# Strassen's scheme moved from the down products to the up products of an FFN

## The chip, the cores and the metric

The kernel runs on one core of one Trainium2 chip. The metric is the time of one launch on the device in microseconds; the median of several runs counts. The engines of a core work from queues of their own and wait for one another through semaphores: TensorE (PE: matmuls and, beside them, weight loads), VectorE (DVE), ScalarE (ACT), GpSimd (POOL) and SyncE (SP, which starts the transfers).

## What is computed

One step of a streaming encoder with two layers, for 512 prompt tokens and 64 sample tokens, which share all weights (576 tokens; D = 1024, hidden width of the FFN 2816). Each layer is

```
h = x + 1/2 * SwiGLU_1(rms(x))
h = h + concat(A, B, C)(rms(h) @ w_in) @ w_out      # latent attention, window attention, a recurrence
h = h + 1/2 * SwiGLU_2(rms(h))
h = h + sigmoid(rms(h) @ ple_gate) * (p @ ple_proj)

def swiglu(u, w_up, w_down):
    gate, val = jnp.split(u @ w_up, 2, axis=-1)
    return (jax.nn.silu(gate) * val) @ w_down
```

and a norm ends it. All is float32. The change concerns the four SwiGLU steps (two in each of two layers) and the places where their input is made.

## The kernel before

Everything lies transposed: 128 features on the partitions and the 576 tokens along a row, in two halves of 288. `h` is eight such tiles. A matmul multiplies a 128x128 block of weights by one half, 128x288.

A float32 product is made of three faster ones. Each operand is split into a high part, rounded to the type the matmul reads, and a low part, which is the rest: x·w = x_hi·w_hi + x_lo·w_hi + x_hi·w_lo (`dense`, lines 1721 to 1731; the matmul is line 1730). So a tile of 128 outputs from 1024 inputs takes 8 x 3 x 2 = 48 matmuls. The gain of a norm is put into the split of x; the factor 1/rms (`r`) is a row that is multiplied in afterwards, when VectorE reads the product (`scaled`, L1041).

The weights stream in chunks of 512 KB (128x1024). SP starts a chunk's transfer into one of four places, ScalarE copies it to `w_hi` (L703, or L706 for Strassen's items), VectorE subtracts to get `w_lo` (L1013, or L1018), and TensorE uses it. There are four slots of each, and `step` makes the parts of the chunk that is three ahead of the one in use. What stands in which order is written out by hand for each engine: the code of an engine is its queue, and `ev` makes the semaphore of each kind of event.

The FFN takes its 22 pairs of column blocks (a gate block and a value block of 128 hidden columns) in the groups `FF_GROUPS` = 8, 8 and 6. For a group it makes all up products, then all down products into `h`.

- Up products are plain: two chunks of 48 matmuls for a pair. VectorE multiplies both with r, ScalarE takes silu, VectorE multiplies gate and value (L1149), and the hidden tile is split.
- Down products of the groups of eight follow Strassen's scheme with two by two blocks (`down_pair`, L1734; the matmul is L1752): two chunks give seven products of 12 matmuls for what would take 96. Of the weights, GpSimd makes four sums (`combine_weights`, L1647, 128x512 each); of the hidden tiles, it makes T1 to T4 (`combine_hidden`). VectorE adds each product into `h` (`add_product`, L1104).
- Down products of the group of six are plain.

Four chunks of weights are placed in `raw_s` for Strassen's pairs, in two sets, one for each pair in turn. An item of such a pair is one or two quarters (128x512) of the sums: three items of 128x1024 and one of 128x512. The product's places in the eight PSUM banks are used in turn.

The first up product of an FFN reads `xg_hi` and `xg_lo`, made tile by tile while the tiles of `out` (before the second FFN) or of `gate` (before the next layer's first) are computed (`xg_split` on ScalarE, `xg_rest`, L1045, on VectorE). GpSimd squares the tiles of `h` meanwhile and adds them up (L1606, L1608). At the start of the kernel the squares are added by VectorE (L1061).

TensorE waits for an item's low part and for the bank it will fill:

```
pe.wait_ge(wlo_ready.sem, wlo_ready.at(layer, n + 1, more * 4))
pe.wait_ge(drained.sem, drained.at(layer, u + 1 - slots, more * 4))
```

Of the kernel before, what the change touches and what calls it, by code (L numbers as in the profile page):

```python
# [30 lines left out]
P = 128  # L31
# [29 lines left out]
def levels_beside(at):  # L61

    if not 0 <= at < len(TAIL):
# [7 lines left out]
SPLIT = 8  # L71
OPS = 7
B11, T1, B21, B22, T3, T2, T4 = range(OPS)
PARTS = 6
PAIR_ITEMS = 4
PRODUCTS = (("P1", 0, "A11", B11, (0, 1, 2, 3)), ("P5", 0, "S1", T1, (1, 3)), ("P2", 1, "A12", B21, (0,)),
            ("P3", 1, "S4", B22, (1,)), ("P6", 2, "S2", T2, (1, 2, 3)), ("P4", 2, "A22", T4, (2,)),
            ("P7", 3, "S3", T3, (2, 3)))
OPENS = 25
GROUP_STEPS = 26  # L80


def plan():

    stored, items, uses, freed, raw = {}, {}, {}, [], {}
    at_place = [0] * 4

    def use(name):
        uses[name] = len(uses)

# [5 lines left out]
    def chunk(name, *made):  # L96
        load(name, len(stored) % RAW_SLOTS)
        items[name] = len(items)
        for m in made or (name,):
            use(m)  # L100
        freed.append(("made", len(uses)))

    def pair(f, g, q):
        for i in range(2):
            load(f"{f}.{g}.down{2 * q + i}", 2 * (q % 2) + i)
            use(f"{f}.{g}.down{2 * q + i}")
        before = PARTS * PAIR_NO[f, g, q]
        for i in range(PAIR_ITEMS):
            items[f"{f}.{g}.pair{q}.{i}"] = len(items)
            freed.append(("part", before + 2 * i + 2) if i < 3 else ("made", len(uses)))  # L110

    def ffn(f):
        for g, pairs in enumerate(FF_GROUPS):
            for q in range(2 * pairs):
                chunk(f"{f}.{g}.up{q}")
                if g == 0 and q == 1:
                    use(f"{f}.norm")
            if pairs == SPLIT:
                for q in range(KD // 2):
                    pair(f, g, q)  # L120
                continue
            for m in range(KD):
                chunk(f"{f}.{g}.down{m}")

    ffn("ffn1")
    for name in W_IN:
        if name == "spare":
            load(name, len(stored) % RAW_SLOTS)
            items[name] = len(items)
            freed.append(("made", len(uses)))  # L130
            continue
        chunk(name)
        if name == "f1":
            use("mix.norm")
        if name == "cq1":
            use("ckv.norm")
        if name == "swk":
            use("kr.sum")
        if name == "swv":
            use("cq.norm")  # L140
        if name == "g0":
            use("swv.turn")
    for m in range(KD):
        chunk(f"out{m}")
    ffn("ffn2")
    for half in range(2):
        chunk(f"proj{half}", *(f"proj{half}.{m}" for m in range(4)))
        for m in range(4):
            chunk(f"gate{4 * half + m}")
            if half == 0 and m == 0:  # L150
                use("ple.norm")
    assert len(items) % W_SLOTS == 0 and len(stored) % RAW_SLOTS == 0
    return stored, items, uses, freed, raw, at_place


PAIR_NO = {key: i for i, key in enumerate((f, g, q) for f in ("ffn1", "ffn2") for g in range(2) for q in range(KD // 2))}
DR, CH, US, FREED, RAW, AT_PLACE = plan()
N_DR, N_CH, N_PAIRS = len(DR), len(CH), len(PAIR_NO)
ITEM = {i: name for name, i in CH.items()}
PAD_US = -len(US) % 4  # L160
N_US = len(US) + PAD_US


# [74 lines left out]
def hybrid_step(nc, x_t, p_t, w_all, uq, ukv, par_d, logits_d, cos_sin, ident_d, ones_d, head_ones_d, comb_d,  # L238
# [3 lines left out]
    with ctx:  # L242
# [37 lines left out]
        sink8 = place("sink8", [P, 6])  # L280
        p_raw = place("p_raw", [P, 2, TOK])
# [5 lines left out]
        ops_lo_at = dense_at + 4 * CHUNK_W * 4  # L287
        ops_lo = place("ops_lo", [P, OPS, SPLIT // 2, HALF], F32R, at=ops_lo_at)
        ops_raw = place("ops_raw", [P, OPS, SPLIT // 2, HALF], at=ops_lo_at)
        keep = place("keep", [P, SPLIT // 2, TOK], at=ops_lo_at + OPS * (SPLIT // 2) * HALF * 4)  # L290
# [4 lines left out]
        gate = place("gate", [P, 2, TOK], at=dense_at)  # L295
        val = place("val", [P, 2, TOK], at=dense_at + 2 * T_BYTES)
        mv = [place(f"mv{i}", [P, 9, P], at=dense_at + 4 * (1 - i) * T_BYTES) for i in range(2)]
        score = place("score", [P, 2, 2, 257], at=dense_at)
        p_hi = place("p_hi", [P, 2, TOK], F32R, at=dense_at + 4 * T_BYTES)
        p_lo = place("p_lo", [P, 2, TOK], F32R, at=dense_at + 6 * T_BYTES)  # L300
# [3 lines left out]
        pp = place("pp", [P, 4, TOK], at=v_at)  # L304
# [10 lines left out]
        assert ops_lo_at + OPS * (SPLIT // 2) * HALF * 4 + (SPLIT // 2) * TOK * 4 <= top[0]  # L315

        def arena(i):
# [8 lines left out]
            m.ops_hi = place(f"ops_hi_{i}", [P, OPS, SPLIT // 2, HALF], F32R, at=hid_at)  # L326
            m.gates = place(f"gates_{i}", [P, 2, TOK], at=hid_lo_at + 6 * T_BYTES)
# [46 lines left out]
        def bank(u):  # L374
            return 2 * (u % (2 if beside_hgrn(u) else 4))

        def beside_hgrn(u):

            return US["ckv"] <= u <= US["swq2"]
# [32 lines left out]
        part_made = ev("part_made", PARTS * N_PAIRS)  # L412
        h_step = ev("h_step", GROUP_STEPS * 4)
        t_done = ev("t_done", 64)
        ops_t_hi = ev("ops_t_hi", 32)
        ops_ready = ev("ops_ready", 64)
# [6 lines left out]
        hid_ready = ev("hid_ready", 12)  # L423
        xhi_ready = ev("xhi_ready", 32, 8)
        xg_ready = ev("xg_ready", 32, 8)
# [3 lines left out]
        inverted = ev("inverted", 4)  # L429
# [17 lines left out]
        p_in = ev("p_in", 16)  # L447
# [92 lines left out]
        def pair_at(f, g, q):  # L540
            return PAIR_NO[f, g, q]

        def product_bank(v0, i):
            return (bank(v0) + i) % 8

        def split_group(f, g):
            return g + (2 if f == "ffn2" else 0)

        def quarter(q, name):

            n = ("A11", "A22", "A21", "A12", "S1", "S2", "S3", "S4").index(name)
            return n if q % 2 == 0 else (n + 4) % 8

        ITEM_PARTS = (("A11", "S1"), ("A12", "S4"), ("S2", "A22"), ("S3",))

        def item_quarters(q, i):

            return sorted(quarter(q, name) for name in ITEM_PARTS[i])

        def item_place(q, i, name):  # L560
            return item_quarters(q, i).index(quarter(q, name))

        def item_raw(q, i):

            at = item_quarters(q, i)
            if len(at) == 1:
                return raw_s[q % 2][:, at[0]:at[0] + 1, :]
            return raw_s[q % 2][:, at[0]:at[1] + 1:at[1] - at[0], :]
# [4 lines left out]
        def pair_item(name):  # L573
# [15 lines left out]

        def loads():  # L590
# [10 lines left out]
        ORDER, BEFORE = loads()  # L601
# [3 lines left out]
        def _(sp):  # L605
            m = arenas[0]

            def load(layer, name, wait=True):

                place, no = RAW[name]  # L610
                if no > 1 or layer:
# [3 lines left out]
            for name in ORDER[0:RAW_SLOTS]:  # L615
# [1687 lines left out]
```

## Time and profile before

| | |
|---|---|
| median of 3 runs | 2404.86 us (2403.54 to 2408.2) |
| profiled execution | 2412.24 us, its span 2410.5 us |
| TensorE | busy 98% of the span, granted clock 0.997 |
| VectorE, ScalarE, GpSimd | busy 61%, 35%, 25% |
| transfers | 81 GB/s on average |

The span runs from the first to the last event of the profiled execution; clock 1.00 is the higher of TensorE's two levels, 2.4 GHz. TensorE is busy in nearly all 40 slices of the span. VectorE's share changes from stage to stage, between 4 and 8 tenths, and GpSimd's between none and 5.

### The profile page before, as it was taken

Reading aid. Unit: us, or ns where it says so; the run is one execution under the profiler, and the core shown is the slowest. Engines: PE = TensorE matmul, PEld = TensorE weight load, DVE = VectorE, ACT = ScalarE, POOL = GpSimd, SP = SyncE. Lnnn points to the kernel's source line nnn. Section 1 sums busy time; section 2 is a strip of 40 time slices with the busy share of each in tenths; the row PEclk is TensorE's granted clock in tenths of the full one; section 3 lists DMA queues with packets and bytes.
Section 4 is the critical chain, followed back from the end, with each engine's and each line's share of the span. In section 5 each row is a group of like instructions: output and inputs, shape, how many; then the busy total and the mean of one; then the engine's idle time right before and its main releaser. Section 6 shows DMA issues by size and latency. Waiting matters only on the chain. (4 is left out here: it accounts for less than half of the span.)

```text
span 2410.5 us, 44172 instructions
## 1 busy us (share of the span) xinstructions
PE 2358.1 (98%) x18814; PEld 2287.3 (95%) x18814; DVE 1479.1 (61%) x1998; ACT 850.8 (35%) x1259; POOL 600.6 (25%) x450
## 2 busy tenths in 40 slices
PE   8999999999999999999999999999989999999997
PEld 8999999987799999999999999999967999999997
DVE  6574755787545574845656658457865457657466
ACT  4332323435533332323333323234366233223231
POOL 0331503101131422404305123040021415023043
PEclk9999999999999999999999999999999999999999
DMA  4222232211012222233221322332110222223221
GB/s 158 70 100 84 79 121 96 80 62 50 1 62 79 79 97 96 71 100 102 81 79 70 106 87 86 102 105 71 63 32 1 86 75 77 97 78 107 87 88 66
DMA packets 60306, 194.53 MB, mean 81 GB/s; under 512 B 9137, under 2 KB 13489, under 8 KB 60153
## 3 DMA queue, kind: packets, MB, share of 16 engines
q1 hardware_dynamic: 58864, 190.12, 23.7%
q8 instruction: 103, 1.69, 0.3%
q10 hardware_dynamic: 1296, 2.38, 0.3%
q14 instruction: 43, 0.34, 0.0%
HBM read 188.59 MB, written 3.88 MB: 80 GB/s over the span
## 5 line engine op out<-in xcount | busy, mean ns | idle before, releaser
L1730 PE MATMUL ps<-xg_hi,w_hi 128*128 128x288 f32 x3616 | 779.1, 297 | 12.7 <-DVE w_lo L1013 11.0
L1730 PE MATMUL ps<-xg_hi,w_lo 128*128 128x288 f32 x3616 | 774.3, 296 | 0.0
L1730 PE MATMUL ps<-xg_lo,w_hi 128*128 128x288 f32 x3616 | 774.1, 296 | 0.0
L1730 PEld LDWEIGHTS ps<-xg_hi,w_hi 128*128 128x128 f32 x3616 | 582.8, 189 | 16.7 <-DVE w_lo L1013 11.0
L1730 PEld LDWEIGHTS ps<-xg_lo,w_hi 128*128 128x128 f32 x3616 | 583.2, 189 | 0.0
L1730 PEld LDWEIGHTS ps<-xg_hi,w_lo 128*128 128x128 f32 x3616 | 582.9, 189 | 0.0
L1013 DVE TENSOR_TENSOR w_lo<-w_raw,w_hi 128x1024 fp32r<-128x1024 f32 x280 | 356.7, 1275 | 199.8 <-ACT w_hi L703 199.5
L703 ACT ACTIVATE w_hi<-w_raw 128x1024 fp32r<-128x1024 f32 x280 | 292.9, 1047 | 148.9 <-PE ps L1730 67.4
L1752 PE MATMUL ps<-ops_hi,w_hi 128*128 128x288 f32 x896 | 264.8, 296 | 0.0
L1752 PE MATMUL ps<-ops_lo,w_hi 128*128 128x288 f32 x896 | 264.4, 295 | 0.0
L1752 PE MATMUL ps<-ops_hi,w_lo 128*128 128x288 f32 x896 | 263.4, 294 | 0.0
L1647 POOL TENSOR_TENSOR raw_s<-raw_s 128x512 f32<-128x512 f32 x128 | 192.0, 1513 | 90.5 <-DVE w_lo L1018 43.3
L1018 DVE TENSOR_TENSOR w_lo<-raw_s,w_hi 128x1024 fp32r<-128x1024 f32 (+1 forms) x128 | 172.9, 1351 | 40.0 <-ACT w_hi L706 40.0
L1104 DVE SCALAR_TENSOR_TENSOR h<-ps,h 128x288 f32<-128x288 f32 (+3 forms) x224 | 168.4, 752 | 9.5 <-DVE h L1104 0.5
L706 ACT ACTIVATE w_hi<-raw_s 128x1024 fp32r<-128x1024 f32 (+1 forms) x128 | 119.0, 948 | 153.7 <-POOL raw_s L1647 104.2
L1752 PEld LDWEIGHTS ps<-ops_hi,w_hi 128*128 128x128 f32 x896 | 168.7, 188 | 2.2 <-DVE w_lo L1018 1.3
L1752 PEld LDWEIGHTS ps<-ops_hi,w_lo 128*128 128x128 f32 x896 | 168.4, 188 | 0.0
L1752 PEld LDWEIGHTS ps<-ops_lo,w_hi 128*128 128x128 f32 x896 | 168.2, 188 | 0.0
L1654 POOL TENSOR_TENSOR ops_raw<-keep 128x288 f32<-128x288 f32 x32 | 25.8, 807 | 460.5 <-DVE keep L1149 460.5
L1730 PE MATMUL ps<-hid_hi,w_hi 128*128 128x288 f32 x640 | 137.3, 296 | 0.0
L1730 PE MATMUL ps<-hid_hi,w_lo 128*128 128x288 f32 x640 | 137.0, 296 | 0.0
L1730 PE MATMUL ps<-hid_lo,w_hi 128*128 128x288 f32 x640 | 137.0, 296 | 0.0
(249 smaller groups left out, 2595.2 us busy)
## 6 DMA issues: line engine op xcount, KB each, us to landing
w_raw<-w_all SPq DMA_DIRECT2D x280, 512.0 KB, 3.3
raw_s<-w_all SPq DMA_DIRECT2D x64, 512.0 KB, 4.1
h<-x_t ACTq DMA_DIRECT2D x8, 288.0 KB, 7.6
y_t<-y SPq DMA_DIRECT2D x16, 144.0 KB, 1.9
uq_w<-uq SPq DMA_DIRECT2D x2, 768.0 KB, 5.2
p_raw<-p_t SPq DMA_DIRECT2D x2, 576.0 KB, 5.1
ukv_w<-ukv SPq DMA_DIRECT2D x2, 384.0 KB
ckv<-ckv_c SPq DMA_DIRECT2D x2, 256.0 KB, 5.2
```

The source lines that it names most:

```text
L703: act.activation(w_hi[:, s, :], raw_home(name), ACT.Copy).then_inc(whi_ready.sem, 1)
L706: act.activation(item_slot(w_hi, n, count), item_raw(q, i), ACT.Copy).then_inc(whi_ready.sem, 1)
L1013: dve.tensor_tensor(w_lo[:, s, :], raw_home(ITEM[n]), w_hi[:, s, :].bitcast(F32), ALU.subtract).then_inc(wlo_ready.sem, 1)
L1018: dve.tensor_tensor(item_slot(w_lo, n, count), item_raw(q, i), item_slot(w_hi, n, count).bitcast(F32), ALU.subtract).then_inc(wlo_ready.se ...
L1104: ins = dve.scalar_tensor_tensor(to, src, 0.5, to, ALU.mult, ALU.add)
L1647: pool.tensor_tensor(W(to), W(x), W(y), op).then_inc(s_done.sem, 1)
L1654: pool.tensor_tensor(ops_raw[:, T1, k, :], keep[:, k, HALF:TOK], keep[:, k, 0:HALF], ALU.subtract).then_inc(t_done.sem, 1)
L1730: ins = pe.matmul(ps[:, bank(u) + c, 0:HALF], w, m[:, k, c * HALF:(c + 1) * HALF], start=(k == kts[0] and i == 0), stop=(k == kts[-1] and ...
L1752: ins = pe.matmul(ps[:, product_bank(v0, i), 0:HALF], w, x[:, op, k, :], start=(k == 0 and e == 0), stop=(k == 3 and e == 2))
```

## The change

Every up pair follows Strassen's scheme and every down product is plain.

- `up_pair` makes seven products of 12 matmuls for a pair of column blocks, named P1 to P7. The order is P1 P2 P6 P5 P3 P7 P4, and in the first pair of an FFN P1 P5 P2 P3 P6 P7 P4. The products go round six PSUM banks; a product waits until VectorE has read the one that filled its bank before (`bank_wait`). Banks 6 and 7 hold r, which VectorE writes there.
- GpSimd makes the four sums of weights for all 22 pairs (`combine`): S1 and S2 of pair t+1 after the low part of item 1 of pair t, S4 and S3 after that of item 2. The sums of the hidden tiles are gone.
- VectorE makes seven adds (L1161 of the changed kernel), multiplies gate (L1213) and value (L1174) with r from PSUM, makes their product (L1177) and the low part of the hidden tile (L1183). The sums of a pair alternate between `c_even` and `c_odd`. ScalarE copies P1 out of PSUM (`p1`), takes silu and the high part of the hidden tile.
- The x operands (B11, T1, B21, B22, T3, T2, T4) are made where `xg_hi` and `xg_lo` were made before the FFN: high parts by ScalarE (`operand_hi`), sums and low parts by VectorE (`operand_sums`, `operand_lo`).
- TensorE's loops over chunks are written out.

The matmuls of an FFN are 2904 for 3072. The diff, cut to what the prediction speaks of:

```diff
+ITEM_PARTS = (("A11", "A12"), ("S2", "S1"), ("S4", "S3"), ("A22",))
...
+PRODUCT = dict(P1=(0, "A11", B11), P2=(0, "A12", B21), P6=(1, "S2", T2), P5=(1, "S1", T1), P3=(2, "S4", B22),
+               P7=(2, "S3", T3), P4=(3, "A22", T4))
...
+ORDER = ("P1", "P2", "P6", "P5", "P3", "P7", "P4")
...
+FFN_BANKS = 6
...
+            def operand_hi(L, f, t, gain, to):
...
+                if t < 4:
+                    act.activation(to.x_hi[:, B11, k, :], h[:, t, 0:HALF], ACT.Copy, scale=scale).then_inc(xop_hi.sem, 1)
...
+                both = slice(B21, B22 + 1)
+                act.activation(x_raw[:, both, k, :], halves(h[:, t, :]), ACT.Copy, scale=scale).then_inc(x_scaled.sem, 1)
+                act.activation(to.x_hi[:, both, k, :], halves(h[:, t, :]), ACT.Copy, scale=scale).then_inc(xop_hi.sem, 1)
+                act.wait_ge(x_half.sem, x_half.at(L, operands(f) + 4 + 3 * (t - 3)))
+                act.activation(to.x_hi[:, T3:T4 + 1, k, :], x_raw[:, T3:T4 + 1, k, :], ACT.Copy).then_inc(xop_hi.sem, 1)
...
             def ffn(L, f):
+                r_psum = ps[:, FFN_BANKS:FFN_BANKS + 2, 0:HALF]
...
+                    def rest(t):
...
+                        summed(t, 5)
+                        add(t, "P4", c[:, 2, :], u3[:, :], 7)
+                        summed(t, 7)
+                        dve.tensor_tensor(c[:, 2:4, :], c[:, 2:4, :], r_psum, ALU.mult).then_inc(v_ready.sem, 1)
+                        dve.wait_ge(v_ready.sem, v_ready.at(L, p + 1))
+                        dve.wait_ge(silu_done.sem, silu_done.at(L, p + 1))
+                        dve.tensor_tensor(c[:, 2:4, :], c[:, 0:2, :], c[:, 2:4, :], ALU.mult).then_inc(prod_done.sem, 1)
...
                     for t in range(pairs):
...
                         step(L, n)
...
+                        if t:
+                            rest(t - 1)
+                        dve.wait_ge(p1_done.sem, p1_done.at(L, p + 1))
...
+                        add(t, "P2", c[:, 0, :], p1[:, :], 1)
+                        if t:
+                            hidden_lo(t - 1)
+                        step(L, n + 1)
+                        add(t, "P6", u2[:, :], p1[:, :], 2)
...
+                        add(t, "P5", c[:, 1, :], u2[:, :], 3)
+                        step(L, n + 2)
...
+                        add(t, "P3", c[:, 1, :], c[:, 1, :], 4)
+                        if g == 0 and t == 0:
+                            add(t, "P7", u3[:, :], u2[:, :], 5)
...
+                            add(t, "P5", c[:, 3, :], u3[:, :], 6)
...
+                            dve.reciprocal(r_psum, halves(r[:, :])).then_inc(drained.sem, 1)
...
+                        dve.tensor_tensor(c[:, 0:2, :], c[:, 0:2, :], r_psum, ALU.mult).then_inc(g_ready.sem, 1)
+                        if not (g == 0 and t == 0):
+                            add(t, "P7", u3[:, :], u2[:, :], 5)
...
+                            add(t, "P5", c[:, 3, :], u3[:, :], 6)
+                        step(L, n + 3)
...
+            def combine(L, f, g, t, steps):
...
+                sums = (("S1", "A21", "A22", ALU.add, 1), ("S2", "S1", "A11", ALU.subtract, 1),
+                        ("S4", "A12", "S2", ALU.subtract, 2), ("S3", "A21", "A11", ALU.subtract, 2))
+                for no in steps:
+                    to, x, y, op, i = sums[no]
+                    if t:
+                        pool.wait_ge(wlo_ready.sem, wlo_ready.at(L, CH[f"{f}.{g}.pair{t - 1}.{i}"] + 1))
...
                     pool.tensor_tensor(W(to), W(x), W(y), op).then_inc(s_done.sem, 1)
...
+            def up_pair(L, f, g, t):
...
+                for j, name in enumerate(order_of(f, g, t)):
...
+                    pe.wait_ge(wlo_ready.sem, wlo_ready.at(L, n + item + 1))
+                    bank_wait(L, f, g, t, i)
...
+                    for k in range(KD // 2):
+                        if first:
+                            pe.wait_ge(xop_ready.sem, xop_ready.at(L, ready_at + 2 * k))
...
+                        for e, (w, x) in enumerate(((wh, m.x_hi), (wh, x_lo), (wl, m.x_hi))):
+                            ins = pe.matmul(ps[:, i % FFN_BANKS, 0:HALF], w, x[:, op, k, :],
+                                            start=(k == 0 and e == 0), stop=(k == KD // 2 - 1 and e == 2))
+                    ins.then_inc(up_made.sem, 1)
...
-                        with pe.Fori(0, pairs // 2) as i:
-                            four(i, c0, u0, False)
```

The first place is VectorE's queue inside a group of eight. Before, one pair of column blocks there reads: (`ops_lo` are the low parts of the down products' operands, `gates` the gate tile, `p_raw` the value tile.)

```order
L1013 TENSOR_TENSOR w_lo<-w_raw,w_hi 128x1024
L1041 TENSOR_TENSOR gates_108<-ps,r 128x576
L1124 TENSOR_TENSOR ops_lo<-ops_raw,ops_hi_107 128x3x288
L1013 TENSOR_TENSOR w_lo<-w_raw,w_hi 128x1024
L1041 TENSOR_TENSOR p_raw<-ps,r 128x576
L1149 TENSOR_TENSOR p_raw<-gates_108,p_raw 128x576
L1160 TENSOR_TENSOR ops_lo<-p_raw,ops_hi_107 128x2x288
```

In the changed kernel, VectorE's queue from the short low part of a pair to the third low part of the next one is as follows. `c_even` belongs to the pair that ends, `c_odd` to the one that runs; p, u_81 and u_82 are the buffers p1, u2 and u3.

```order
L1047 TENSOR_TENSOR w_lo<-raw_s_76,w_hi 128x512
L1161 TENSOR_TENSOR c_even_110<-ps,u_82 128x288
L1174 TENSOR_TENSOR c_even_110<-c_even_110,ps 128x576
L1177 TENSOR_TENSOR c_even_110<-c_even_110 128x576
L1161 TENSOR_TENSOR c_odd<-ps,p_80 128x288
L1183 TENSOR_TENSOR hid_lo_108<-c_even_110,hid_hi_107 128x576
L1047 TENSOR_TENSOR w_lo<-raw_s_75,w_hi 128x1024
L1161 TENSOR_TENSOR u_81<-ps,p_80 128x288
L1161 TENSOR_TENSOR c_odd<-ps,u_81 128x288
L1047 TENSOR_TENSOR w_lo<-raw_s_75,w_hi 128x1024
L1161 TENSOR_TENSOR c_odd<-ps,c_odd 128x288
L1213 TENSOR_TENSOR c_odd<-c_odd,ps 128x576
```

Two more adds (P7 and P5 again) and the third low part of 128x1024 follow before the next short one. Seven operations of a pair have become fifteen.

The second place is VectorE's queue beside the last tiles of `out`, before an FFN. Before, each tile has an add, a low part of x and one of weights:

```order
L1539 TENSOR_TENSOR h<-ps,h 128x576
L1045 SCALAR_TENSOR_TENSOR xg_lo_104<-h,par,xg_hi_103 128x576
L1013 TENSOR_TENSOR w_lo<-w_raw,w_hi 128x1024
L1539 TENSOR_TENSOR h<-ps,h 128x576
L1045 SCALAR_TENSOR_TENSOR xg_lo_104<-h,par,xg_hi_103 128x576
```

In the changed kernel a tile there has these operations on VectorE (`x_raw` holds sums before the split, `x_lo` the low parts):

```order
L1584 TENSOR_TENSOR h<-ps,h 128x576
L1042 TENSOR_TENSOR w_lo<-w_raw,w_hi 128x1024
L1087 SCALAR_TENSOR_TENSOR x_raw<-h,par,x_raw 128x288
L1090 SCALAR_TENSOR_TENSOR x_raw<-h,par,x_raw 128x288
L1093 TENSOR_TENSOR x_raw<-x_raw 128x288
L1109 TENSOR_TENSOR x_lo<-x_raw,x_hi_109 128x2x288
L1109 TENSOR_TENSOR x_lo<-x_raw,x_hi_109 128x3x288
```

Three dependent sums and a second low part have come in, and the weights' low part stands ahead of them.

## Rows read from the trace of the kernel before

**Rows 1.** The page's line of busy time by engine.

```profile
PE 2358.1 (98%) x18814; PEld 2287.3 (95%) x18814; DVE 1479.1 (61%) x1998; ACT 850.8 (35%) x1259; POOL 600.6 (25%) x450
```

**Rows 2.** TensorE's waits by line: total us, times, longest us.

```profile
PE ps L1730 <- DVE w_lo L1013: 11.0, 1, 11.0
...
PE ps L2048 <- issue: 3.2, 8, 0.8
```

**Rows 3.** The chain of waits in order: start us, us, engine and line.

```profile
1930.99 89.59 PE ps L1730 x672
2020.58 44.75 PE ps L1752 x336
```

**Rows 4.** Stretches: their us, busy us of engines, TensorE clock, DMA share, GB/s.

```profile
10.99:161.60 150.61, 150.61 (x1108) 150.07 (x1108) 104.15 (x114) 57.58 (x74) 41.40 (x32) 1.00 0.28 94
161.60:308.90 147.30, 147.30 (x1106) 146.90 (x1104) 90.63 (x101) 45.27 (x56) 41.30 (x32) 1.00 0.25 86
308.90:424.50 115.60, 115.60 (x867) 115.43 (x867) 54.81 (x61) 33.83 (x40) 25.66 (x13) 1.00 0.33 109
727.98:876.30 148.32, 148.26 (x1110) 147.54 (x1108) 95.70 (x101) 48.31 (x59) 44.87 (x34) 1.00 0.23 79
1202.80:1351.10 148.30, 148.30 (x1109) 147.64 (x1109) 96.14 (x103) 48.90 (x60) 44.52 (x34) 1.00 0.23 79
```

**Rows 5.** Timeline of VectorE near 153 us: start us, us, instruction.

```profile
152.90 1.22 DVE L1018 TENSOR_TENSOR w_lo<-raw_s,w_hi 128x1024 fp32r<-128x1024 f32 x1
...
154.70 0.68 DVE L1018 TENSOR_TENSOR w_lo<-raw_s,w_hi 128x512 fp32r<-128x512 f32 x1
```

**Rows 6.** Timeline of VectorE near 2394 us.

```profile
2394.09 0.46 DVE L1580 TENSOR_TENSOR val<-gate,pp 128x288 f32<-128x288 f32 x1
2394.58 0.46 DVE L1583 TENSOR_TENSOR h<-h,val 128x288 f32<-128x288 f32 x1
2395.07 0.46 DVE L1585 TENSOR_TENSOR val<-h 128x288 f32<-128x288 f32 x1
2395.45 0.45 DVE L1580 TENSOR_TENSOR val<-gate,pp 128x288 f32<-128x288 f32 x1
```

**Rows 7.** VectorE's reads of PSUM by tile: least, mean, most ns.

```profile
L1041 DVE TENSOR_TENSOR p_raw<-ps,r x32: 756/757/759, 78.7 to 2168.0; 128x576 f32<-128x576 f32 x32
```

**Rows 8.** A group of VectorE's: busy us, mean ns, idle before.

```profile
L1035 DVE RECIPROCAL r<-r 128x576 f32<-128x576 f32 x8 | 30.0, 3752 | 41.3 <-ACT r L716 41.3
```

**Rows 9.** Timeline of VectorE near 106 us, with idle time before.

```profile
105.06 1.48 DVE L1149 TENSOR_TENSOR p_raw<-gates,p_raw 128x576 f32<-128x576 f32 x1
107.29 0.76 DVE L1160 TENSOR_TENSOR ops_lo<-p_raw,ops_hi 128x576 fp32r<-128x576 f32 x1 [0.76 <-ACT ops_hi L773]
108.24 1.56 DVE L1018 TENSOR_TENSOR w_lo<-raw_s,w_hi 128x1024 fp32r<-128x1024 f32 x1 [0.19 <-ACT w_hi L706]
```

**Rows 10.** Timeline of GpSimd near 134 and 731 us.

```profile
133.92 1.29 POOL L1647 TENSOR_TENSOR raw_s<-raw_s 128x512 f32<-128x512 f32 x1 [3.83 <-DVE w_lo L1018]
...
135.36 1.56 POOL L1647 TENSOR_TENSOR raw_s<-raw_s 128x512 f32<-128x512 f32 x1
...
730.75 1.81 POOL L1608 TENSOR_TENSOR acc<-acc,sq 128x576 f32<-128x576 f32 x1
```

**Rows 11.** Timeline of VectorE at the same two places.

```profile
134.43 1.33 DVE L1018 TENSOR_TENSOR w_lo<-raw_s,w_hi 128x512 fp32r<-128x512 f32 x1
...
731.21 2.44 DVE L1013 TENSOR_TENSOR w_lo<-w_raw,w_hi 128x1024 fp32r<-128x1024 f32 x1
```

**Rows 12.** Timeline of GpSimd near 2384 us.

```profile
2383.47 1.15 POOL L1606 TENSOR_TENSOR sq<-h 128x576 f32<-128x576 f32 x1 [3.74 <-DVE h L1569]
2384.69 1.43 POOL L1608 TENSOR_TENSOR acc<-acc,sq 128x576 f32<-128x576 f32 x1
```

**Rows 13.** Timeline of VectorE at the start of the kernel.

```profile
19.12 5.10 DVE L1061 TENSOR_TENSOR acc<-acc,sq 128x576 f32<-128x576 f32 x6
```

**Rows 14.** Timeline of GpSimd near 140 us.

```profile
140.54 1.93 POOL L1647 TENSOR_TENSOR raw_s<-raw_s 128x512 f32<-128x512 f32 x1 [2.37 <-DMA raw_s<-w_all]
```

More of the change, by code:

```diff
@@ L94, in load, with chunk, pair, turn @@
         stored[name] = len(stored)
-    def chunk(name, *made):
+    def chunk(name, *made, bank):
         load(name, len(stored) % RAW_SLOTS)
         items[name] = len(items)
-        for m in made or (name,):
-            use(m)
+        for i, m in enumerate(made or (name,)):
+            use(m, bank[i] if made else bank)
         freed.append(("made", len(uses)))
-    def pair(f, g, q):
+    def pair(f, g, t):
         for i in range(2):
[L105 to L110, printed above, removed]
+            load(f"{f}.{g}.up{2 * t + i}", 2 * (t % 2) + i)
+        for i, done in enumerate(items_done(f, g, t)):
+            items[f"{f}.{g}.pair{t}.{i}"] = len(items)
+            freed.append(("up", OPS * (hid_before(f, g) + t) + done))
     def ffn(f):
+        use(f"{f}.norm", FFN_BANKS)
         for g, pairs in enumerate(FF_GROUPS):
[L114 to L121, printed above, removed]
-            for m in range(KD):
-                chunk(f"{f}.{g}.down{m}")
+            for t in range(pairs):
+                pair(f, g, t)
+            for m in range(KD):
+                chunk(f"{f}.{g}.down{m}", bank=(DOWN_BANK[g] + 2 * m) % FFN_BANKS)
+    first = {"f0": 4, "f1": 6, "mix.norm": 0, "q0": 2, "q1": 4, "i0": 6, "i1": 0}
+    beside = [0]
+    def turn():
+        beside[0] += 1
+        return 2 * (beside[0] % 2)
     ffn("ffn1")
@@ L1608, in square, with squares @@
                 pool.tensor_tensor(acc[:, :], acc[:, :], sq[:, :], ALU.add).then_inc(acc_done.sem, 1)
-            def squares(L, set_no, wait, norm, count=KD):
-                for t in range(count):
+            def squares(L, set_no, wait, norm, tiles=range(KD)):
+                for t in tiles:
                     wait(t)
@@ new lines, in ffn @@
+                    for t in range(pairs):
+                        up_pair(L, f, g, t)
+                    last = hid_before(f, g) + pairs - 1
+                    for d in range(KD):
+                        n, u = CH[f"{f}.{g}.down{d}"], US[f"{f}.{g}.down{d}"]
+                        ready(L, n, u)
+                        if d < 3:
+                            pe.wait_ge(c_step.sem, c_step.at(L, OPS * last + (4, 6, 7)[d]))
+                        wait = (lambda k: pe.wait_ge(hid_ready.sem, hid_ready.at(L, hid_before(f, g) + k + 1))) \
+                            if d == 0 else None
+                        dense(n, u, m.hid_hi, m.hid_lo, tuple(range(pairs)), wait=wait).then_inc(made.sem, 1)
```

669 lines of the change are left out of this document (310 added, 359 removed).

## The prediction

> **What bounds the kernel now.** I read the busy line of the page first: TensorE is busy 2358.1 of 2410.5 us, VectorE 1479.1, ScalarE 850.8, GpSimd (POOL) 600.6 [rows 1]. The list of TensorE's waits comes second; its longest is the 11.0 us before the first matmul [rows 2], so it is nearly always fed. The chain of waits then gives the price of a matmul: 89.59 us for 672, or 0.1333 each, and the same 44.75/336 = 0.133 in the Strassen products of `down_pair` [rows 3]. I use 0.1336 with what lies between loops. Last come the stretches of the groups, one row for each: a group of eight column pairs takes 147.30 to 150.6 us and the group of six 115.6, with TensorE busy throughout at clock 1.00, VectorE busy 91 to 104 in the former, GpSimd 41 [rows 4]. So the bound is TensorE's count of matmuls, and VectorE has a third of each group free.
>
> **What the change takes from TensorE.** An up pair becomes 7 products of 12 matmuls, 84 for 96, 264 fewer in the 22 pairs of an FFN, while the down products of the two groups of eight go back from 336 to 384 matmuls, 96 more. That is 168 fewer per FFN and 672 in all: 672 x 0.1336 = -89.8 us if nothing else came to bind. A pair is now 84 x 0.1336 = 11.22 us of matmuls instead of 12.83.
>
> **What it gives to VectorE.** I add up a pair from start to start. A wide subtraction starts 0.08 before its predecessor ends: 1.22 gives 1.14 for a low part of 128x1024, 0.68 gives 0.60 for 128x512 [rows 5]; three and one are 4.02. Adds of 288 columns start 0.38 after one another when independent and 0.49 when one needs the other [rows 6]; of the seven, four have a dependent behind: 4 x 0.49 + 3 x 0.38 = 3.10. The two multiplications with r, product and low part of the hidden tile are 576 wide at 0.757, a PSUM operand included [rows 7]: 0.68 each, with 0.11 more where the next depends on it, 2.83 in all. Sum 9.95. Between product and hidden low part stands ScalarE's copy: the product that ends at 106.54 lets the low part start at 107.29 and the next weights' at 108.24, 1.70 after it [rows 9], which adds 0.72. VectorE's pair is 10.67 us, just inside TensorE's 11.22.
>
> The page "VectorE: DVE Perf Modes" of the Trainium skill (section "The DRAIN you can't avoid") says that a semaphore between two operations costs nothing more, since the pipeline drains anyway. The rows here differ: a dependent start comes 0.49 after its predecessor's and an independent one 0.38 [rows 6]. By the page the four dependent adds would be 0.44 shorter, and the total about 8 us lower, since not all of them lie on the chain.
>
> **What GpSimd does to it.** Four sums of 128x512 per pair now come for all 22 pairs, 1.29 each [rows 10], and they block VectorE where both of its inputs lie in SBUF: a 128x512 low part asked for at 134.43 took 1.33 instead of 0.68 because the sum that had started at 133.92 ended only at 135.21 [rows 10, 11]. It works the other way too: the next sum waited for that low part until 135.76 and is recorded from 135.36 with 1.56 [rows 10]. At 731.21 a low part asked during a sum of 1.81 and took 2.44 [rows 10, 11]. The one who asks first goes first, and an add with its operand in PSUM is not held (0.756 to 0.759 throughout [rows 7]).
>
> Now the order of a pair. The sums S1 and S2 are released by the low part of item 1, S4 and S3 by that of item 2. I set the third product's add (P3) at 0. Gate multiplication 0.49, P7 1.17, P5 1.66; the third low part asks at 2.04, when S1 has run from 0.16 to 1.46 and S2 is at it from 1.60 to 2.90, so it starts 0.73 late and ends at 3.99. The short one runs 3.91 to 4.59. P4's add is at 4.51, the value multiplication at 5.00, the product asks at 5.79. S4 waited behind the short low part and ends at 5.75; S3 asks at 5.70, 0.1 us ahead of the product, and runs to 7.0: the product starts 1.06 late and ends at 7.61. Hidden low part 8.37, low part 0 9.32, P6 10.46, P5 10.95, low part 1 11.33, next P3 12.46. So 10.67 + 0.73 + 1.06 = **12.46 us a pair**, over the 11.22; TensorE waits 1.24 in each, before P4 for the bank that P1 filled.
>
> "SBUF — State Buffer" in the Trainium skill (section "Who interferes with whom") agrees that this is an exclusive lock held for the whole instruction, that VectorE with at most one SBUF input is free of it, and that "Issue order, not op shape, decides who blocks"; rows 10 and 11 bear that out.
>
> **A group in this rhythm.** From its start to the first pair's P4 add I take 12.5: 11.22 of matmuls and 1.3 for the low parts that stand ahead of that add (estimate from the round above). Then of seven steps five have both waits, one has no held low part any more (11.73) and the last has neither (10.67). The tail from the last P4 add is 3.55 (add 0.49, value 0.79, product and ScalarE's turn 1.52, low part 0.75), after which 342 of 384 down matmuls remain, 45.7. Sum 12.5 + 62.3 + 11.73 + 10.67 + 3.55 + 45.7 = 146.45 for 147.30. Six pairs: 12.5 + 37.38 + 11.73 + 10.67 + 3.55 + 258 x 0.1336 = 110.33 for 115.60 [rows 4]. The two are -6.1 per FFN and -24.5 in four FFNs.
>
> **The first group of each FFN.** Its x operands (T1 to T4, high and low parts) are made by ScalarE and VectorE while the tiles ahead are computed. One of tiles 4 to 7 of `out` needs an add 0.8, low parts 1.14, three dependent sums 1.47, low parts of 576 and 864 columns 1.9 and a ScalarE copy between (0.75): 6.1, and GpSimd squares each tile meanwhile (1.15 and 1.43 [rows 12]), holding some of them. TensorE's tile is 48 matmuls, 6.4 us. VectorE falls behind, and P2, which needs all of B21, comes at about 12 instead of 3.2 after the start. Five products 8.0 bring P7's end to 18.6; then follow two adds 1.0, the reciprocal 3.75 [rows 8], a multiplication 0.7, low parts 1.95 and 0.68, and two held starts of 1.06: P4's add at 28.8 instead of 12.5. The group takes 28.8 + 133.95 = 162.75 for 148.3: +14.45 in each of two. (133.95 is the sum above without its 12.5.) Behind the `gate` tiles each tile has two more operations of 576 and a ScalarE turn, some 5 us by the last: 33.9, so 167.85 for 148.32, +19.6. At the kernel's start nothing lies ahead to hide it. I take 31 for the operands (first weights and half the tiles to 11 as now, then four tiles of 5), 5.10 for the sums of squares [rows 13], which stand ahead of the first add, and the 16.6 from P2 to P4 as above: 52.7, with one held start 54. The end is 188.0 for 161.6: +26.4.
>
> **At no cost.** ScalarE's copies (57 of 150 us busy now [rows 4]) stand beside matmuls. The weights' transfers are as many as before; a chunk lands 4.8 us after the low part that frees its place (135.76 to 140.54 [rows 14]), so the next-but-one pair's land at 9.4 and are wanted at 12.6. If that cover were gone each pair would pay the difference. TensorE's code is unrolled, 6687 rows to 11506; the longest wait for issue of a line of now is 3.2 us, on an unrolled line [rows 2]; the added 4819 rows make it between nothing and 3.2 x 4819/6687 = 2.3 us. I take nothing.
>
> **Sum.** -24.5 + 28.9 + 19.6 + 26.4 = +50.4. The profiled execution took 2412.24 (span 2410.5), so 2462.6; its median runs lie 7.4 below (2404.86), so **2455 us**.
>
> **Rivals.** *The product goes first* (0.18). The 0.1 us by which S3 asks ahead is the narrowest step here; if ScalarE's turns or VectorE's starts are that much shorter, the product runs before S3 and the pair is 11.40. 16 steps in each of four FFNs save 1.06, less the 0.55 in the last step of 12 groups that the matmuls themselves take: -61, so 2394 us, faster. For it: the order is decided by less than the rows' scatter; against it: S4 too is then still near. *TensorE stays the bound* (0.13): sums fall into gaps and the starts cost half my price. A start loses 20.9, 20.9, 26.0 and 32.8 against the bare count (162.75 - 141.9 and so on), 100.6 in all; -89.8 + 50.3 = -39.5, 2365 us. For it: VectorE's bare pair is 10.67. Against it: GpSimd needs 5.2 and VectorE's two-input work 5.4 of the same 11.22. *Dearer starts* (0.05): half as much again, +50, 2505 us. *The Strassen scheme removes nothing* I leave out: the count of matmuls is in the program.
>
> **How the numbers follow.** Forecast 0.64 with its own range 2425 to 2485: step price off by 0.4 us on 64 steps is 26, starts off by a third 25. The whole range 2385 to 2486 leaves the 0.13 and the 0.05 outside. A measurement of this kernel tells 0.2% (4.8 us) from no change. Faster 0.28 (TensorE-bound 0.13, product first nearly all of its 0.18 less 0.03), same 0.04, slower 0.68.
>
> **What would show it.** In the profile after: VectorE's step from pair to pair 12.5; the third low part of a pair near 1.9 and the product near 1.75 us instead of 1.2 and 0.75; TensorE waiting about 1.2 before each P4 for VectorE's adds; second and third groups of 146 and 110 us; the first P2 of an FFN 8 to 13 us late; the first P4 add near 54 us. A step near 11.3 with TensorE without waits, or a product of 0.75 us, would make me wrong; starts that TensorE passes without waiting would take away the largest term.

## The result and the profile after

The changed kernel takes 2491.61 us (median of 4; 2489.79 to 2494.07) against 2404.2 for the kernel before, a ratio of 1.0361 (95% interval 1.0343 to 1.0379). It is slower, as forecast, but by 87 us instead of 50, and outside the range, which ended at 2486.

The busy line of the page after, which answers to [rows 1]:

```profile
PE 2301.9 (92%) x18142; PEld 2217.3 (89%) x18142; DVE 1862.4 (75%) x2598; ACT 972.0 (39%) x1443; POOL 742.7 (30%) x546
```

TensorE has 672 matmuls fewer and is busy 56 us less, yet the span has grown from 2410.5 to 2492.2. TensorE's waits, by line (total us, times, longest), which answer to [rows 2]:

```profile
PE ps L1825 <- DVE u L1161: 63.0, 52, 2.7
PE ps L1825 <- DVE x_lo L1109: 43.2, 9, 8.5
PE ps L1773 <- DVE hid_lo L1183: 17.8, 12, 2.6
PE ps L1825 <- DVE w_lo L1047: 13.5, 1, 13.5
```

Before, the only long wait was that of the first matmul. Now there are four kinds, all for VectorE: its adds inside the pairs (63.0), the x operands at the starts (43.2), the last hidden tile of each group (17.8), and the first low part of the weights at the kernel's start (13.5). The stretches of the groups, which answer to [rows 4] (us, busy us of the engines, clock): the start up to the end of the first group; the second and the third group of the first FFN; the third group of the second FFN; the first group of that FFN; the projection and gate tiles between the layers; and the first group of layer 1.

```profile
0.00:190.31 190.31, 150.14 (x1062) 146.17 (x1063) 144.03 (x182) 75.14 (x99) 55.36 (x44) 0.96 0.28 95
190.31:338.09 147.78, 141.44 (x1058) 140.18 (x1058) 107.66 (x136) 50.83 (x64) 44.24 (x32) 1.00 0.26 86
338.09:451.13 113.04, 107.42 (x794) 106.57 (x794) 88.28 (x112) 45.05 (x57) 46.74 (x29) 0.98 0.33 112
1067.79:1179.43 111.64, 106.03 (x794) 105.17 (x794) 91.55 (x113) 46.01 (x58) 46.18 (x29) 1.00 0.28 95
756.34:919.99 163.65, 146.37 (x1062) 144.31 (x1062) 125.62 (x149) 58.42 (x73) 56.85 (x40) 0.96 0.24 78
1179.43:1250.57 71.14, 67.83 (x485) 67.27 (x485) 55.99 (x59) 24.83 (x33) 28.44 (x18) 0.95 0.22 75
1250.57:1420.95 170.38, 147.81 (x1064) 145.72 (x1063) 130.08 (x156) 61.49 (x77) 55.86 (x40) 0.94 0.22 75
```

A group of eight takes 147.78 where 146.45 was forecast, a group of six 113.04 and 111.64 for 110.33, a first group 163.65 for 162.75 and 170.38 for 167.85, and the kernel's first group ends at 190.31 for 188.0. One round of VectorE in the second group, and GpSimd's sums beside it:

```profile
224.08 0.45 DVE L1161 TENSOR_TENSOR c_even<-ps,c_even 128x288 f32<-128x288 f32 x1
224.57 0.75 DVE L1213 TENSOR_TENSOR c_even<-c_even,ps 128x576 f32<-128x576 f32 x1
...
226.10 2.66 DVE L1047 TENSOR_TENSOR w_lo<-raw_s,w_hi 128x1024 fp32r<-128x1024 f32 x2
228.68 0.45 DVE L1161 TENSOR_TENSOR c_even<-ps,u 128x288 f32<-128x288 f32 x1
229.16 0.76 DVE L1174 TENSOR_TENSOR c_even<-c_even,ps 128x576 f32<-128x576 f32 x1
229.95 1.83 DVE L1177 TENSOR_TENSOR c_even<-c_even 128x576 f32<-128x576 f32 x1
231.70 0.45 DVE L1161 TENSOR_TENSOR c_odd<-ps,p 128x288 f32<-128x288 f32 x1
232.53 0.76 DVE L1183 TENSOR_TENSOR hid_lo<-c_even,hid_hi 128x576 fp32r<-128x576 f32 x1 [0.39 <-ACT hid_hi L787]
...
236.61 0.45 DVE L1161 TENSOR_TENSOR c_odd<-ps,c_odd 128x288 f32<-128x288 f32 x1
```

```profile
224.34 2.74 POOL L1697 TENSOR_TENSOR raw_s<-raw_s 128x512 f32<-128x512 f32 x2 [5.70 <-DVE w_lo L1047]
228.24 2.92 POOL L1697 TENSOR_TENSOR raw_s<-raw_s 128x512 f32<-128x512 f32 x2 [1.16 <-DVE w_lo L1047]
```

From P3's add to the next P3's add it is 12.53 us (forecast 12.46). The row of 2.66 holds the third low part and the short one: held by S2, they take 0.8 more than alone. The product (L1177) takes 1.83 instead of 0.76, since S3 asked just ahead of it: the second of the two sums of the last row, S3, is recorded from 229.88, the product from 229.95. The multiplication ahead of it (L1174), which reads PSUM, took 0.76 while S4 ran. Every group shows the same round.

### The profile page after: what moved, and what is told of

The parts are those of the page before. It is cut to its first block and busy times, and to the rows that moved or that the text cites. A ratio compares the mean times of both kernels' runs of the same rounds, so it can differ in the third digit from the quotient of the medians.

```text
span 2492.2 us, 44369 instructions
## 1 busy us (share of the span) xinstructions
PE 2301.9 (92%) x18142; PEld 2217.3 (89%) x18142; DVE 1862.4 (75%) x2598; ACT 972.0 (39%) x1443; POOL 742.7 (30%) x546
## 5 line engine op out<-in xcount | busy, mean ns | idle before, releaser
L1825 PE MATMUL ps<-x_hi,w_hi 128*128 128x288 f32 x2464 | 738.8, 300 | 124.1 <-DVE u L1161 63.0
L1825 PE MATMUL ps<-x_lo,w_hi 128*128 128x288 f32 x2464 | 734.7, 298 | 0.0
L1825 PE MATMUL ps<-x_hi,w_lo 128*128 128x288 f32 x2464 | 731.9, 297 | 0.0
L1825 PEld LDWEIGHTS ps<-x_hi,w_hi 128*128 128x128 f32 x2464 | 471.3, 191 | 138.8 <-DVE w_lo L1047 87.2
L1825 PEld LDWEIGHTS ps<-x_hi,w_lo 128*128 128x128 f32 x2464 | 470.5, 191 | 0.0
L1825 PEld LDWEIGHTS ps<-x_lo,w_hi 128*128 128x128 f32 x2464 | 470.2, 191 | 0.2
L1773 PE MATMUL ps<-hid_hi,w_hi 128*128 128x288 f32 x1664 | 359.3, 298 | 17.8 <-DVE hid_lo L1183 17.8
L1773 PE MATMUL ps<-xg_hi,w_hi 128*128 128x288 f32 x800 | 175.6, 301 | 3.7 <-DVE pp L1601 3.3
L1773 PE MATMUL ps<-xg_hi,w_lo 128*128 128x288 f32 x800 | 172.3, 297 | 0.0
L1773 PE MATMUL ps<-xg_lo,w_hi 128*128 128x288 f32 x800 | 172.0, 297 | 0.0
L1773 PEld LDWEIGHTS ps<-xg_hi,w_hi 128*128 128x128 f32 x800 | 129.8, 190 | 5.8 <-DVE w_lo L1042 3.5
```

The costliest lines, as they stand in the source:

```text
L1773: ins = pe.matmul(ps[:, bank(u) + c, 0:HALF], w, m[:, k, c * HALF:(c + 1) * HALF], start=(k == kts[0] and i == 0), stop=(k == kts[-1] and ...
L1825: ins = pe.matmul(ps[:, i % FFN_BANKS, 0:HALF], w, x[:, op, k, :], start=(k == 0 and e == 0), stop=(k == KD // 2 - 1 and e == 2))
```

## The experiments

All were timed beside the kernel before on the same chip, where that took 2408.6 to 2410.9 us. The changed kernel was not timed there; its 2491.6 stands beside 2404.2. So a difference between a run's time and 2491.6 is uncertain by some 4 to 7 us, and the ratios to the kernel before are the safer comparison. The times of single groups come from the profiled executions.

**no_sums.** GpSimd's four sums of a pair are cut to one column each, and the items are made from unsummed quarters, so that the FFN computes something else with the same matmuls:

```diff
-                    pool.tensor_tensor(W(to), W(x), W(y), op).then_inc(s_done.sem, 1)
+                    pool.tensor_tensor(W(to)[:, 0:1], raw_s[t % 2][:, quarter(t, "A21"), 0:1], raw_s[t % 2][:, quarter(t, "A22"), 0:1], op).then_inc(s_done.sem, 1)
...
```

> The changed kernel with GpSimd's four sums of weights cut to one column each; the Strassen items are made from unsummed quarters, so the FFN's values are not the reference's. Theory A (the pair's step of 12.53 us is VectorE's 10.7 plus two waits for GpSimd's sums, 0.73 before the third low part and 1.06 before the product): both waits go, the third low part takes 1.22 and the product 0.76 us, the matmuls' 11.25 become the step; 16 steps per FFN gain 1.28 or less, 65 us in all, and the starts a few more: about 2422 us. Theory B (VectorE's own count of operations or TensorE's clock sets the step): step 12 us or more, above 2470 us.

2377.56 us, ratio 0.9867 (0.9851 to 0.9884). The second group of the first FFN:

```profile
175.67:315.72 140.05, 140.05 (x1059) 140.05 (x1058) 96.19 (x136) 51.52 (x64) 8.16 (x32) 1.00 0.27 91
```

TensorE has no idle time left, and the group is 7.7 shorter. Theory A holds (the product is back at 0.76 us), and the run is 44 us faster than A expected: the pair's matmuls take 88.83/8 = 11.1 and not 11.25, and each first group gains 6 to 8 beyond the 7.7. So part of what a start costs above a later group came from GpSimd's sums too: in the second FFNs 16 us in the changed kernel, 10 and 9 here. In the first groups, where VectorE and not TensorE sets the pace, its step is 10.62 us; the prediction had added up 10.67 for its bare work.

**late_s3 and spread.** The same work with the sums released elsewhere. The first moves S3 alone:

```diff
-                    if t:
-                        pool.wait_ge(wlo_ready.sem, wlo_ready.at(L, CH[f"{f}.{g}.pair{t - 1}.{i}"] + 1))
+                    if t:
+                        if no < 3:
+                            pool.wait_ge(wlo_ready.sem, wlo_ready.at(L, CH[f"{f}.{g}.pair{t - 1}.{i}"] + 1))
+                        elif t > 1:
+                            pool.wait_ge(prod_done.sem, prod_done.at(L, p - 1))
...
```

> The same work; only S3 is released elsewhere, after the product of gate and value instead of after the low part of item 2. Theory A (S3's asking 0.1 us ahead of the product costs it 1.06): the product takes 0.8 instead of 1.83, the hidden low part 1.24 instead of 0.76 with 0.19 of it given back; the third low part stays at 2.05; step 12.53 - 1.05 + 0.29 = 11.77; 64 steps of 0.76 are 49 us: 2443 us. Theory B (the two engines' shares add up wherever S3 stands): 2480 us or more.

2433.27 us, ratio 1.0094 (1.0075 to 1.0112): 58 us under the changed kernel's 2491.6 (64 by the ratios), 49 expected. VectorE there:

```profile
209.45 0.75 DVE L1174 TENSOR_TENSOR c_odd<-c_odd,ps 128x576 f32<-128x576 f32 x1
210.24 0.76 DVE L1177 TENSOR_TENSOR c_odd<-c_odd 128x576 f32<-128x576 f32 x1
210.91 0.45 DVE L1161 TENSOR_TENSOR c_even<-ps,p 128x288 f32<-128x288 f32 x1
211.75 1.23 DVE L1183 TENSOR_TENSOR hid_lo<-c_odd,hid_hi 128x576 fp32r<-128x576 f32 x1 [0.38 <-ACT hid_hi L787]
```

The product is back at 0.76, the hidden low part pays 0.47 in its place, of which 0.19 was a wait anyway. The step is 11.66. So the 0.07 us by which S3 asked ahead of the product cost about 60 us in all. The second run moves all but S1:

```diff
...
+                        if no == 1:
+                            pool.wait_ge(wlo_ready.sem, wlo_ready.at(L, CH[f"{f}.{g}.pair{t - 1}.3"] + 1))
+                        if no == 2 and t > 1:
+                            pool.wait_ge(prod_done.sem, prod_done.at(L, p - 1))
+                        if no == 3:
+                            pool.wait_ge(wlo_ready.sem, wlo_ready.at(L, CH[f"{f}.{g}.pair{t}.0"] + 1))
```

> The same work; GpSimd's sums are released elsewhere: S1 after the low part of item 1 as now, S2 after the short low part, S4 after the product of gate and value, S3 after the next pair's first low part, so that each runs beside adds that read PSUM. Theory A, with the one who asks first going first: the third low part is not held (1.22), the product 0.2 us, the hidden low part 0.65, the second weight low part 0.6; step 11.9 instead of 12.53, 2450 us. Theory B (the sums cost VectorE the same wherever they stand): step 12.5, 2490 us.

2407.39 us, ratio 0.9987 (0.9978 to 0.9997): level with the kernel before, and 43 us better than Theory A expected. The step is 11.33, not 11.9, and nearly the whole second group is TensorE's:

```profile
182.14:322.63 140.49, 140.29 (x1059) 140.05 (x1058) 101.46 (x136) 51.55 (x64) 42.29 (x32) 1.00 0.28 91
```

VectorE's 11.33 is over TensorE's 11.1 and still costs nothing: over eight pairs it falls back by 6 x 0.2 us, and the last pair, with no sums beside it, takes 10.7.

**no_prep and no_squares.** What makes the starts dear. The first makes VectorE's sums and low parts of x one column wide in three FFNs (N = 1), and TensorE reads high parts in their place:

```diff
-                dve.scalar_tensor_tensor(x_raw[:, T2, k, :], h[:, k, 0:HALF], scale, x_raw[:, T3, k, :],
+                dve.scalar_tensor_tensor(x_raw[:, T2, k, 0:N], h[:, k, 0:N], scale, x_raw[:, T3, k, 0:N],
...
```

> VectorE's sums and low parts of the x operands are one column wide in three of the four FFNs (not in the first of the kernel), and TensorE reads high parts in their place, so values differ from the reference. Theory A (the starts are dear because VectorE makes the operands late): the first P2 comes without the 8.5 us wait, the first P4 add is held only by the reciprocal (3.75) and the adds behind it, about 17 us after the start instead of 29 to 33; the gate tiles lose their 5 us; 12.5, 12.5 and 22 us, together about -47: 2444 us. Theory B (most of a start is TensorE's lower clock after its waits): the first P4 add still beyond 24 us, above 2470 us.

2469.31 us, ratio 1.0248 (1.0231 to 1.0265), a miss for A in size and hardly under B's 2470: a start gains 6 and not 12.5, layer 1's first FFN with its gate tiles 12 and not 22. The first P4 add comes 23.0 and 22.7 us after the start in the second FFNs (A: 17, B: beyond 24; 29.2 and 29.4 in the changed kernel). This run alone does not decide; warm, below, rules B out. The groups of VectorE's operations say why A was short (T2's sum; busy us, mean ns of one):

```profile
L1092 DVE SCALAR_TENSOR_TENSOR x_raw<-h,par,x_raw 128x1 f32<-128x1 f32 x12 | 16.6, 1387 | 0.4
```

One column takes 1.39 us: it is the wait for GpSimd's instructions that is paid, hardly the work. The second makes the squares, and the adds that sum them, one column wide:

```diff
-                pool.tensor_tensor(sq[:, :], h[:, t, :], h[:, t, :], ALU.mult).then_inc(sq_done.sem, 1)
+                pool.tensor_tensor(sq[:, 0:1], h[:, t, 0:1], h[:, t, 0:1], ALU.mult).then_inc(sq_done.sem, 1)
...
```

> GpSimd's squares of h and their sums are one column wide, so the norms are not the reference's. Theory A (in the tiles ahead of an FFN VectorE's two-input operations are held by GpSimd's squares): the x sums of 288 take 0.5 instead of 1.4 to 1.5 us, VectorE keeps pace with the out tiles until GpSimd's sums of weights, TensorE's wait before the first P2 falls from 8.5 to about 2 us, about 6 us gained in each of three starts: 2473 us. Theory C (VectorE is late by the count of its operations alone): no change, 2490 us.

2471.6 us, ratio 1.0262 (1.0244 to 1.0279), as A has it in time: 7 and 6 us in the second FFNs, 11 in layer 1's first with its gate tiles. The sums T3 and T2 fall to 0.73 and 0.93 us on average and not to 0.5: ahead of the second FFN they take 0.51 and 0.52 where GpSimd has only the narrow squares, and 1.4 to 1.6 still where its first sums of weights run (GpSimd's four from 741.23 to 747.60, T3 and T2 from 744.90).

**warm.** Matmuls that nobody reads, in TensorE's wait for the first P2:

```diff
...
+                        if fill:
+                            free(L, US[f"{f}.norm"])
+                            for _ in range(fill):
+                                pe.matmul(ps[:, FFN_BANKS, 0:HALF], w_hi[:, n % W_SLOTS, 0:P], m.x_hi[:, B11, 0, :],
+                                          start=True, stop=True)
```

> The changed kernel with 48 matmuls more (in layer 1's first FFN 40 and 44) that nobody reads, where TensorE waits for the operands of the first P2, in three of the four FFNs. Theory A (a start's end is set by VectorE's queue: operands, lows, reciprocal): TensorE's half-rate stretch behind that wait goes, the matmuls behind it come up to 3 us earlier, but VectorE's chain behind P2 stays; 0 to 1 us gained per start, 2488 to 2492 us. Theory B (TensorE's lower clock after its wait is what makes a start dearer than its operands): 3 to 4 us gained in each, about 2480 us.

2492.18 us, ratio 1.0339 (1.0321 to 1.0357), no gain clear of noise (the changed kernel's interval is 1.0343 to 1.0379). The start of the second FFN, in two stretches of the changed kernel, and then the same of this one:

```profile
756.00:770.00 14.00, 5.08 (x37) 4.61 (x35) 13.60 (x13) 5.91 (x9) 9.95 (x7) 0.79 0.01 2
770.00:786.00 16.00, 16.00 (x103) 15.79 (x104) 14.96 (x16) 8.00 (x9) 6.57 (x5) 0.86 0.20 67
```

```profile
756.00:770.00 14.00, 12.43 (x93) 11.96 (x91) 13.60 (x13) 5.43 (x7) 9.49 (x6) 1.00 0.01 2
770.00:786.00 16.00, 14.30 (x103) 13.89 (x104) 15.90 (x16) 9.07 (x12) 7.51 (x6) 1.00 0.20 67
```

The granted clock had fallen behind a wait of 8.5 us, part of both stretches at the lower level (1.2 GHz). Held up, TensorE does the same 103 matmuls in 14.3 instead of 16.0 us and then waits: VectorE is busy 15 to 16 of the 16 in both. Theory A: the second FFNs' first groups gain 1.0 and 0.6 us, B's 3 to 4 do not come.

**best1, best2, psum_only, best3.** Ways to a faster kernel. best1 adds an order to VectorE's queue (early: not in an FFN's first pair), with releases to suit it:

```diff
...
+                        if early:
+                            step(L, n + 2)
                         add(t, "P6", u2[:, :], p1[:, :], 2)
...
```

> The same work. GpSimd: S1 and S2 after the low part of item 1, S4 after the short low part, S3 after the product of gate and value; in an FFN's first pair S1 and S2 wait for the short low part. VectorE: the low part of item 1 stands ahead of the adds of P6 and P5, so that these, P3, the gate multiplication, P7 and P5 run beside two sums. Theory A: only the hidden low part is still held (0.5), the step falls from 11.33 of the run 'spread' to the matmuls' 11.1; first starts 2 us less each; 2407 - 14 - 8 = 2385 us on that chip. Theory B (11.33 is not VectorE's): 2400 us or more.

2408.59 us, ratio 0.9996 (0.9984 to 1.0009). A miss (2385 expected): the step did fall to 11.1, but the group (140.31; 140.49 in spread) could gain next to nothing, since TensorE had already set it in spread. Three of the four starts are 1.2 to 2.1 us longer than in spread, the fourth is level. In the first groups the step of the second pair is 12.4 to 13.8 here and 11.3 in spread, which points at the late first sums; no run tests them alone. psum_only puts the scaled x tiles in PSUM, with the changed kernel's own releases:

```diff
-                act.activation(x_raw[:, both, k, :], halves(h[:, t, :]), ACT.Copy, scale=scale).then_inc(x_scaled.sem, 1)
+                if t > 4:
+                    act.wait_ge(xop_ready.sem, xop_ready.at(L, operands(f) + 8 + 2 * (t - 5) + 1))
+                act.activation(ps[:, FFN_BANKS:FFN_BANKS + 2, 0:HALF], halves(h[:, t, :]), ACT.Copy, scale=scale).then_inc(x_scaled.sem, 1)
...
-                scale, x_raw[:, B22, k, :],
+                scale, ps[:, FFN_BANKS + 1, 0:HALF],
...
```

> The changed kernel with only the scaled x tiles (B21, B22) in PSUM, GpSimd's sums released as they are. Theory A (GpSimd's squares and sums hold VectorE in the tiles ahead of an FFN): 7 us less in the second FFN of each layer, 0 to 2 in the others, the pairs' step stays 12.53: 2475 us. Theory C (the gain of best2 came with the other release): 2490 us.

2470.35 us, ratio 1.0244 (1.0225 to 1.0263), 2475 expected. T2 (L1090) and T3 (L1087) in the changed kernel:

```profile
L1090 DVE SCALAR_TENSOR_TENSOR x_raw<-h,par,x_raw 128x288 f32<-128x288 f32 x16 | 21.4, 1335 | 0.6
...
L1087 DVE SCALAR_TENSOR_TENSOR x_raw<-h,par,x_raw 128x288 f32<-128x288 f32 x16 | 16.1, 1003 | 3.7 <-ACT x_raw L754 3.7
```

and in psum_only, where T3 (L1089) reads PSUM and T2 (L1092) does not:

```profile
L1092 DVE SCALAR_TENSOR_TENSOR x_raw<-h,par,x_raw 128x288 f32<-128x288 f32 x16 | 16.6, 1039 | 0.6
...
L1089 DVE SCALAR_TENSOR_TENSOR x_raw<-h,par,ps 128x288 f32<-128x288 f32 x16 | 8.1, 507 | 3.5 <-ACT ps L756 3.5
```

The work is the same; T3 falls from 1.00 to 0.51, T2 only from 1.34 to 1.04: its two inputs, h and T3, both still lie in SBUF. The second FFNs' first groups fall by 8 us each. best2 is best1 with it:

> As best1, and ScalarE writes the scaled x tiles (B21, B22) to the PSUM banks that later hold r, so that the sums T3 and T4 and the low parts of B21 and B22 read one operand from PSUM. Theory A (in the starts VectorE's two-input operations are held by GpSimd): T3 0.5 instead of 1.4 us, T4 and the low part never above 0.5 and 0.76; about 1.5 us less for each of the last tiles, TensorE's wait for the first P2 5 us shorter in ffn2 of both layers, as much in layer 1's first FFN, 2 at the kernel's start: 15 us under best1, 2370 us. Theory C (the count of operations makes VectorE late): no change against best1.

2394.51 us, ratio 0.9933 (0.9919 to 0.9948): 14 under best1 as expected (the 2370 missed as best1's 2385 had), nearly all from the second FFNs: their first groups are 7 shorter each, layer 1's first FFN gains nothing and the kernel's start 1.3. best3 is spread with it:

> The release of 'spread' and x tiles in PSUM together; no reordered low part and no late first sums, which had cost best1 1 to 3 us a start. 2407.4 - 15 = 2392 us, 2 us under best2 and 0.7% under the kernel before. If the two gains overlap: 2400 us.

2389.42 us, ratio 0.9910 (0.9895 to 0.9925), 2392 expected: 0.9% faster than the kernel before and 102 us under the changed one. TensorE's wait for the x operands of the second FFN of layer 0 is 1.2 us there (7.5 in spread). Layer 1's first FFN still has two of 5.5 and 5.6 (6.8 and 6.7 in spread), and the kernel's start its 13.4.

## Why the prediction was right in direction and short in size

**The round held.** 12.53 for 12.46 us, the two waits at the two places, 11.69 and 10.7 for the last steps. no_sums, late_s3 and spread show the cause: the waits go with the sums, or move with them. An operation of one column took about as long as a wide one (T2, 1.39 us in no_prep and 1.34 on average in the changed kernel), and one with an operand from PSUM did not wait (T3, 0.51 in psum_only). That agrees with "SBUF — State Buffer" of the Trainium skill ("Who interferes with whom"), by which the loser blocks for the other's whole instruction and a VectorE operation with at most one SBUF input does not contend.

**The term that was mis-sized most: the later groups, -24.5.** They gave -8.4 in the profiled executions, 16.1 short. 6.4 of it is a wait that the sum left out. I took 12.5 from a group's start to the first P4 add, with nothing held on the way, and it was 13.3 in all eight later groups. What stands ahead of that add in VectorE's queue is a low part that S2 holds in the first pair already (start us, us; alone it takes 1.22, and S2 ends at 202.00 here):

```profile
201.05 2.04 DVE L1047 TENSOR_TENSOR w_lo<-raw_s,w_hi 128x1024 fp32r<-128x1024 f32 x1
```

In spread and in no_sums, where S2 is moved or cut, the same stretch takes 12.5 in all eight; in late_s3, which leaves S2, 13.3. Of the rest, 2.2 is the 0.07 of the step and 1.6 the tail. 3.0 is TensorE's lower clock in the down products of two of the four groups of six: 0.98 and 113.04 against 1.00 and 111.64 us above. I had counted all matmuls at the full rate. The wait ahead of these products is 2.4 to 2.6 us in all four groups, and the clock fell behind two of them. 2.7 lies in the kernel before: I set all its groups at 147.30 and 115.60, but one of eight (876.24 to 1021.42) took 145.2, with 6.24 us for 48 up matmuls where the others take 6.42 at the same clock. Why that one was quicker no run tells. (The parts make 15.9 of the 16.1.)

**The first groups, +74.9.** They gave +87.1. The sums for the second FFNs (15.6 and 15.8 where 14.45 was forecast) and the kernel's start (28.5 for 26.4) came near, in part by luck. In the second FFN of layer 0 the wait for P2's operands ended 13.6 us after the start and P7's matmuls 22.1, not 12 and 18.6 (the working's "five products 8.0" from P2 to P7 are four, 6.4 us). Behind P7 it took 7.1 to the P4 add and not 10.2, without the two held starts that the working adds there: 29.2 for 28.8. The share was wrong too: I priced VectorE's count of operations, and no_prep and no_squares show the waits for GpSimd to be as large as that work. The larger miss is layer 1's first FFN, 27.2 for 19.6. I gave the gate tiles ahead of it as hidden, and 5.2 of the 7.6 was there: the stretch of projection and gate tiles took 71.14 at clock 0.95, with a wait of 3.3 for VectorE, by the same matmuls as in this stretch of the kernel before:

```profile
1136.83:1202.80 65.97, 65.00 (x485) 64.44 (x484) 47.99 (x51) 24.04 (x29) 27.17 (x16) 1.00 0.27 89
```

Without the work on x (no_prep) the stretch took 66.2 us and the wait 1.2, without the squares (no_squares) 64.7 with no wait: it took the two together to make VectorE so late there.

**Costs taken as nothing.** The rest of each layer took 1.6 and 1.4 us longer (+3.0 in all). TensorE's waits for one tile of the mixer account for most of it:

```profile
PE ps L1882 <- DVE vT L1070: 3.2, 2, 1.6
```

These two waits were 0.5 us together in the kernel before. The unrolled code cost nothing that the trace shows: TensorE's waits for issue are those of before, 3.2 us on the longest line in both. No transfer is among its waits either. The three errors, 16.1 + 12.2 + 3.0, are the 31.3 by which the span's +81.7 exceeds +50.4. Two slips of the working change little: +19.6 is 19.5 by its own terms, and the bare count of a group is 1056 x 0.1336 = 141.1, not the 141.9 in the rival.

**From the profiled execution to the median** I subtracted 7.4; the profiled execution after was 2494.07, only 2.5 over its median. That is 5 more, and with the 31.3 it turns the forecast's 2455 into 2491.

**The rivals.** "The product goes first" was the right lever: late_s3 made it so and gained 58 to 64 where I had said 61. As a forecast it was wrong, since S3 does win, by 0.07 us. "TensorE stays the bound" is what spread's later groups show, but a start there still costs 16 us above a later group, as in the changed kernel. My range was too narrow: several terms, each taken at its best value, erred in one direction.

## What to carry to other kernels

Where two engines hold one another up, lay out one round with the moment at which each asks, and the first pair of a group as well as those in the middle: the wait that this sum missed stood there. Release the work of the engine that can wait when the other one reads PSUM: here that was worth 84 us (90 by the ratios), and no work was removed. Putting one operand of an operation in PSUM freed it from that wait, and a narrower operation was not freed. A sum of many terms at their best values needs a range that allows for all of them failing the same way. Two that are easily left out: the lower clock behind a wait of TensorE (3.0 us here in two groups), and the stage ahead (5.2 us in the gate tiles), which is not free when the engine that prepares operands there is the one that TensorE waits for.

## What was not expected of the hardware

An operation of one column on VectorE took 1.39 us on average beside GpSimd's squares and sums. TensorE's granted clock was 0.79 and 0.86 in the 30 us around a wait of 8.5 us, and 1.00 with 48 matmuls that nobody reads in that wait; the first group gained 1.0 us by it, since VectorE was the bound. Where TensorE sets the pace (no_sums, spread) a pair's 84 matmuls take 11.1 us, 0.1322 each, a little under the 0.1336 that I had taken.
